# Sample products in three parts behind the own tiles, and a turn of convolved rows moved ahead of partial products

**Profile.** The page is one execution under the profiler, slowest core; times in us unless marked ns, Lnnn a source line. Parts: engine busy times, 40 slices in busy tenths (PEclk is TensorE's granted clock), DMA queues, the critical chain, the costliest instruction groups (busy, mean ns, idle before and its releaser), DMA issues. The chain is left out here.

```text
span 1352.0 us, 46649 instructions; the slowest of 8 cores (1327.3 to 1352.0 us)
## 1 busy us (share of the span) xinstructions
PE 1172.5 (87%) x21075; PEld 1024.5 (76%) x21075; DVE 603.3 (45%) x1343; ACT 468.6 (35%) x994; POOL 279.2 (21%) x296
## 2 busy tenths in 40 slices
PE   2599998898999999999999999789977572799866
PEld 2588898788999999999999999467666562567644
DVE  3743554554453543535535321234327534636444
ACT  3634334333334333243333321332144320515522
POOL 0240341341231312403124100010004302200111
PEclk9798899999999999999999999899977565678869
DMA  7521123112112021120210214363000002844531
GB/s 206 154 64 35 46 51 65 34 34 64 40 44 53 31 80 49 35 80 5 78 49 34 68 30 139 85 186 112 4 5 4 7 4 75 242 153 128 163 104 64
DMA packets 76578, 98.08 MB, mean 73 GB/s; under 512 B 12771, under 2 KB 64329, under 8 KB 76246
## 3 DMA queue, kind: packets, MB, share of 16 engines
q1 hardware_dynamic: 72800, 89.72, 23.9%
q0 software_dynamic: 2272, 5.02, 1.0%
q10 hardware_dynamic: 1310, 0.37, 0.1%
HBM read 80.17 MB, written 15.48 MB: 71 GB/s over the span
## 5 line engine op out<-in xcount | busy, mean ns | idle before, releaser
L1660 PE MATMUL p_pj<-p_x_high,p_w_high 128*128 128x256 f32 x672 | 202.4, 301 | 25.2 <-DVE p_w_low L2057 24.7
L1660 PE MATMUL p_pj<-p_w_high,p_x_high 128*128 128x264 f32 (+3 forms) x704 | 219.7, 312 | 1.4 <-DVE p_w_low L2057 1.4
L1660 PE MATMUL p_pj<-p_w_low,p_x_high 128*128 128x264 f32 (+3 forms) x704 | 203.1, 288 | 0.1
L1660 PE MATMUL p_pj<-p_w_high,p_x_low 128*128 128x264 f32 (+3 forms) x704 | 202.6, 288 | 0.0
L1660 PE MATMUL p_pj<-p_x_high,p_w_low 128*128 128x256 f32 x672 | 190.6, 284 | 0.0
L1660 PE MATMUL p_pj<-p_x_low,p_w_high 128*128 128x256 f32 x672 | 190.4, 283 | 0.0
L1660 PEld LDWEIGHTS p_pj<-p_x_high,p_w_high 128*128 128x128 f32 x672 | 128.4, 191 | 28.7 <-issue 24.9
L1660 PEld LDWEIGHTS p_pj<-p_w_high,p_x_high 128*128 128x128 f32 (+1 forms) x704 | 131.8, 187 | 10.4 <-DVE p_w_low L2057 0.9
L1660 PEld LDWEIGHTS p_pj<-p_w_low,p_x_high 128*128 128x128 f32 (+1 forms) x704 | 132.3, 188 | 3.3
L1660 PEld LDWEIGHTS p_pj<-p_w_high,p_x_low 128*128 128x128 f32 (+1 forms) x704 | 132.3, 188 | 3.0 <-issue 0.2
L1660 PEld LDWEIGHTS p_pj<-p_x_low,p_w_high 128*128 128x128 f32 x672 | 128.7, 192 | 0.6
(11 more groups left out here) (653 smaller groups left out, 2361.1 us busy)
## 6 DMA issues: line engine op xcount, KB each, us to landing
p_x_raw<-in_x_fm SPq DMA_DIRECT2D x32, 512.0 KB, 6.3
p_x_rows<-in_x_rows SPq DMA_DIRECT2D x16, 1024.0 KB
work<-in_w_in SPq DMA_DIRECT2D x8, 1024.0 KB, 10.8
work<-in_w_in SPq DMA_DIRECT2D x12, 512.0 KB, 7.1
att_rows<-p_rows SPq DMA_DIRECT2D x20, 256.0 KB, 3.6
wo<-in_w_out SPq DMA_DIRECT2D x6, 512.0 KB, 7.8
c_kT<-att_rows SPq DMA_DIRECT2D x10, 256.0 KB, 4.7
work<-in_x_fm SPq DMA_DIRECT2D x2, 1024.0 KB, 11.2
```

The costliest lines, as they stand in the source:

```text
L1660: last = mm(out, lhs[a], rhs[b], start=start and n == 0, stop=stop and n == 2)
```

**Starting point.**

| what | value |
|---|---|
| time, median of 3 runs | 1361.21 us (1348.07 to 1380.81) |
| the profiled execution's time | 1354.19 us |
| its span, slowest core (core 3) | 1352.0 us |
| spans of the 8 cores | 1327.3 to 1352.0 us |
| PE busy | 1172.5 us, 87% |
| DVE busy | 603.3 us, 45% |
| ACT busy | 468.6 us, 35% |
| POOL busy | 279.2 us, 21% |

**Reference program.**

```python
h = _rms(x, norm_w[layer]).astype(dt)
p = h @ w_in[layer]
...
y_a, k_rows, v_rows = _mixer_attn(a_q, a_k, a_v, a_g, kv)
y_b, conv_new, sd_new = _mixer_delta(b_qkv, b_g, b_beta, b_a, conv_prefix, s_delta, ...)
y_c, sh_new = _mixer_hgrn(c_q, c_f, c_i, c_g, lower_bounds[layer], s_hgrn, hgrn_norm_w[layer])
y_d, pool_new = _mixer_pool(d_x, d_g, pool_prefix, start_pos, pool_w[layer], pool_scale[layer])
y = jnp.concatenate([y_a, y_b, y_c, y_d], axis=-1) @ w_out[layer]
x = x + y
...
out = _rms(x, final_norm_w).astype(dt)
```

**Change tried.** In the sample's program the turns of the gates (`qcT_ps`) and of the convolved rows (`back_ps`) come ahead of the first four units of partial products, and units 4 to 7 move one place on. A small table of weights is loaded to 8 partitions in place of 128, and three small operations on it work on 8 partitions. In the last program the 56 sample matmuls, in one block before own tile 2, are split: those of rows 2, 0 and 1 before tile 2, of 3 and 4 before tile 3, of 5, 6 and 7 behind tile 3. The chain of the sample (add, squares, total, root, norm, store) comes behind those of the tiles, except that the norm of tile 3 stands between its parts.

```diff
-            load(small[:, :], io["mixer_w"].broadcast_to([P, 2 * D + BW + 2 * H]))
+            load(small[0:R, :], io["mixer_w"].broadcast_to([R, 2 * D + BW + 2 * H]))
...
                 settled()
-                products(0, 1, 2, 3)
-
                 need(pe, "sg_ready", ch)
                 need(pe, "R_read", ch)
                 heads_to_fm(c[3], sig[:, 1, :], "qcT_ps")
...
                 done(last, "back_ps")
-                products(4, 5)
+                products(0, 1, 2, 3)
 
                 settled()
 
                 need(pe, "kC_ready", ch)
                 need(pe, "gcol_tm", ch)
                 heads_to_fm(c[4], zf, "kcT_ps")
-                products(6, 7)
+                products(4, 5)
 
                 need(pe, "qcT_ready", ch)
                 need(pe, "kcT_ready", ch)
                 each_head(c[4], R, lambda h: kcT[:, h, :], lambda h: qcT[:, h, :], "cprod_ps")
+                products(6, 7)
...
-            do_act(ealog[:, :], ealog[:, :], ACT.Exp).then_inc(setup, 1)
+            do_act(ealog[0:R, :], ealog[0:R, :], ACT.Exp).then_inc(setup, 1)
...
-            V.tensor_scalar(pscale[:, :], pscale[:, :], 0.5, None, M).then_inc(setup, 1)
+            V.tensor_scalar(pscale[0:R, :], pscale[0:R, :], 0.5, None, M).then_inc(setup, 1)
...
             turn_attended(3)
-
-            sample_products(*range(LATE_K, KD))
-            sample_products(*range(LATE_K)).then_inc(s_prod, 1)
-
+            sample_products(2, 0, 1).then_inc(raw_read, 1)
             for half in range(2):
                 own_products(2, half, 0, 1)
-            pe.wait_ge(sq_ready, 3)
-            mm(o_ps[:, 2 * P:2 * P + 1], same_row, rstd[:, NT, 0:1], start=True, stop=True).then_inc(tot_ps, 1)
+            sample_products(3, 4)
             for half in range(2):
                 own_products(3, half, 0, 1)
+            sample_products(5, 6, 7).then_inc(s_prod, 1)
+            pe.wait_ge(sq_ready, 5)
+            mm(o_ps[:, 2 * P:2 * P + 1], same_row, rstd[:, NT, 0:1], start=True, stop=True).then_inc(tot_ps, 1)
...
             rms(1, rstd[:, 1, 0:1], 1)
+            for n in (2, 3):
+                square_sum(n)
+                act.wait_ge(sq_ready, n + 1)
+                rms(n, rstd[:, n, 0:1], n)
             act.wait_ge(zs_ready, 1)
             do_act(squares_s, xs[:, :], ACT.Square, accum_out=rstd[:, NT, 0:1]).then_inc(sq_ready, 1)
-            square_sum(2)
             act.wait_ge(tot_ps, 1)
-            rms(NT, o_ps[:, 2 * P:2 * P + 1], 2)
-            act.wait_ge(sq_ready, 4)
-            rms(2, rstd[:, 2, 0:1], 3)
-            square_sum(3)
-            act.wait_ge(sq_ready, 5)
-            rms(3, rstd[:, 3, 0:1], 4)
+            rms(NT, o_ps[:, 2 * P:2 * P + 1], NT)
...
             attended_rest(3)
+            add_total(2)
+            dve.wait_ge(raw_read, 1)
+            norm(1, 1)
+            add_total(3)
+            norm(2, 2)
             dve.wait_ge(xs_in, 16 * 2 * (P // RQ))
             dve.wait_ge(s_prod, 1)
             tt(xs[:, :], s_ps[:, 0:QUARTER], xs[:, :], A).then_inc(zs_ready, 1)
-            add_total(2)
-            norm(1, 1)
-            add_total(3)
-            dve.wait_ge(rstd_ready, 3)
+            norm(3, 3)
+            dve.wait_ge(rstd_ready, NT + 1)
             stt(xs[:, :], xs[:, :], rstd[:, NT, 2:3], finalw_s[:, :], M, M).then_inc(outs_ready, 1)
-            norm(2, 3)
-            norm(3, 4)
...
-            store(0)
-            store(1)
+            for n in range(NT):
+                store(n)
             pool.wait_ge(outs_ready, 1)
             for j in range(P // RQ):
                 pool.dma_start(io["out_s"][:, j * QUARTER:(j + 1) * QUARTER], xs[j * RQ:j * RQ + TS, :])\
                     .then_inc(out_s, 16)
-            for n in range(2, NT):
-                store(n)
```

More of the change, by code:

```diff
@@ L869, in _ @@
             dve.wait_ge(loads, n_loads * 16)
-            V.tensor_scalar(pscale[:, :], pscale[:, :], 0.5, None, M).then_inc(setup, 1)
-            V.tensor_scalar(gatew[:, :].rearrange("p (n a d) -> p n a d", n=2, a=H),
-                            norm_ws.rearrange("p (n d) -> p n d", n=2).unsqueeze(2).broadcast_to([P, 2, H, D]),
+            V.tensor_scalar(pscale[0:R, :], pscale[0:R, :], 0.5, None, M).then_inc(setup, 1)
+            V.tensor_scalar(gatew[0:R, :].rearrange("p (n a d) -> p n a d", n=2, a=H),
+                            norm_ws[0:R, :].rearrange("p (n d) -> p n d", n=2).unsqueeze(2).broadcast_to([R, 2, H, D]),
                             0.5, None, M).then_inc(setup, 1)
@@ L4107, in finish @@
          y3_in, y3_ps, y3_high, y3_low, x3_in, late_high, late_low,
-         ys_in, xs_in, ys_ps, ys_ready, as_ps, as_ready, s_prod, zs_ready, tot_ps, outs_ready,
+         ys_in, xs_in, ys_ps, ys_ready, as_ps, as_ready, raw_read, s_prod, zs_ready, tot_ps, outs_ready,
          stats_in, top0_ready, top_ready, diff_ready, wgt_ready, dens_ready, sum_ready, inv_ready, wn_ready,
@@ L4113, in finish @@
             v_done masked sel_ps o_ready y3_in y3_ps y3_high y3_low x3_in late_high late_low ys_in xs_in ys_ps
-            ys_ready as_ps as_ready s_prod zs_ready tot_ps outs_ready stats_in top0_ready top_ready
+            ys_ready as_ps as_ready raw_read s_prod zs_ready tot_ps outs_ready stats_in top0_ready top_ready
             diff_ready wgt_ready dens_ready sum_ready inv_ready wn_ready scaled pair_ready num_ready yA_ready att_ps
@@ L4194, in sample_products @@
                             last = mm(s_ps[of_group(j), 0:QUARTER], ysT[:, k, :], w[:, j * QUARTER:(j + 1) * QUARTER],
-                                      start=(k == LATE_K and n == 0), stop=(k == LATE_K - 1))
+                                      start=(k == LATE_K and n == 0), stop=(k == KD - 1 and n == 1))
                 return last
```

**Predicted.** TensorE was taken to bound both places in part. Load 0.5 to 1 us, turns 1, wait 1.5, clock 2 and last program 1.5 summed to about 7 us, giving 1354 us, likely 1341 to 1368.

**Effect.** Change in run time: -0.5%.

| | before | changed |
|---|---|---|
| time, median of 19 runs each | 1348.07 us | 1338.84 us (1335.58 to 1344.31) |
| ratio, with 95% interval | | 0.995 (0.9935 to 0.9966) |
| mean span of a core over the runs | 1336.3 us (28 runs, on the chip of the first experiments) | 1328.9 us (19 runs) |
| the profiled execution, its slowest core | 1352.0 us (core 3) | 1336.8 us (core 1) |
| PE busy on that core | 1172.5 us | 1162.9 us |

The two medians of the table hold all runs and are 9.2 us apart; the ratios, the mean spans and the medians of the experiments leave out executions in which one die ran at a lower clock. By the ratio the gain is 6.7 us (0.5% of 1348). The kernel is faster, by less than 2%. The profiled execution of before is a long one of its kind: 1354.19 us beside a median of 1348.07.

What follows compares the result with a forecast made beforehand.

Steps and rivals of the forecast that it cites:

- The level from which the time was counted: Base of the whole forecast: a median of 1361 us from three runs 33 us apart, giving 1354 us.
- The sum, about 7 us faster: Whole kernel: all terms together take off about 7 us; faster by over 2% had chance 0.03, within 2% 0.95.
- The turns in front of the first products fit into the 1.24 us idle that is there, and save 1 us: Sample's program: turns moved ahead fit the idle before the first partial product; about 1 us less on TensorE.
- The rows come back 5 us earlier, and the 1.58 us wait for the normed rows goes: Sample's program: rows return about 5 us earlier, so TensorE's 1.58 us wait for normed rows should go; 1.5 us.
- The fall of the clock goes with it, 8 us at most, 2 counted: Behind that wait, 21 us at granted clock 0.51; if the idle brought it, up to 8 us gained, 2 counted.
- The narrower load, 0.5 to 1 us: Sample's program start: TensorE's first work waits for the small table; loading 8 rows, not 128, saves 0.5 to 1 us.
- The last program, 1.5 us: Last program: tile 3's chain ends 2.5 us earlier; the sample's small stores end last but land sooner; 1.5 us off.

Runs made afterwards that it cites:

- the first experiments: Four follow-ups: old order put back, gap filled in the kernel before, idle put in, gates' turn put back; the kernel before beside them: median 1347.76 us.

**Why the prediction was right in its sum and wrong in its time.**

The main cause of the gain is the new order of TensorE in the sample's program, which puts two turns ahead of the first partial products. It took away the 1.6 us in which TensorE idled before the turn of the normed rows, and with that the fall of the granted clock to its lower level (0.51 of full, 1.2 GHz of 2.4) that stood behind the idle, for up to 41 us on a core. The stretch of partial products went from a mean of 52.5 us (47.0 to 61.2 by core) to 43.9 us (42.6 to 45.1). The order alone, with nothing else changed, gave a ratio of 0.9966 (0.9935 to 0.9997), 4.6 us, where the whole change beside it gave 6.9. With the old order put back in the changed kernel only 1.8 us of the gain were lost by the ratios; the intervals overlap, so the order's share of the whole is known to a few us only. That the idle was the cause is shown by a run with the old order in which eight useless matmuls filled it: no core's clock fell there, the stretch was 46.0 us, and the kernel was 0.53% faster than before while doing more. Not every idle brings a fall: one of 1.2 to 1.5 us put near that place in the changed kernel brought none on any of 8 cores.

Point by point:

- **The level from which the time was counted: wrong, and this put the time outside the range.** The prediction took its 7 us off a median of 1361 us, that of three runs which lay 33 us apart, and said 1354 us, 1341 to 1368. Over 19 runs the kernel before has a median of 1348.07 us; the same 7 us off that give 1341, and 1338.84 was measured. The lowest of the three runs (1348.07) was nearer to the kernel's time than their median.
- **The sum, about 7 us faster: near, and in part by luck.** The ratio gives 6.7 us, the two medians 9.2. But two terms of it were too small, the clock by about 4 us and the load by about 1, and the turns in front, counted as 1 us saved, cost 2.8: misses of nearly the same size that went opposite ways.
- **The turns in front of the first products fit into the 1.24 us idle that is there, and save 1 us: wrong.** The reason given was that VectorE makes their input before the low parts which end that idle. That is true of the convolved rows, but the turn of the gates writes a bank which VectorE must have read first (`R_read`), and this read stands in its list behind the low parts of the last tile and of one weight row. TensorE waited 2.98 us for it, and the first product came 17.7 us after the first transpose in place of 14.9. With the turn of the gates put back behind the first four units, the products began after 14.9 us again.
- **The rows come back 5 us earlier, and the 1.58 us wait for the normed rows goes: right in what it gave.** The turn of the convolved rows came 16.6 us after the first transpose in place of 20.3 (means over the cores), 3.7 us earlier and not 5, and that was enough: in the changed kernel nothing idles before the turn of the normed rows.
- **The fall of the clock goes with it, 8 us at most, 2 counted: the mechanism right, the size too small.** The stretch of products lost 8.6 us on the mean; 1.6 of them are the idle itself and about 1 the turns that moved out of it, so about 6 are the clock. The clock's records agree: the lower level lasted 14.5 us less on the mean core (3.4 in place of 17.9), and with a matmul of 512 columns every 0.43 us in place of 0.23 that makes 6.7 us, an estimate. The Trainium skill's page "TensorE: Matmul & The Clock Gate", section "HAM oscillation — how this bites in real kernels", tells of kernels whose waits throttle the clock, so that the work behind each wait runs slow. The trace agrees in kind, with 0.97 before the idle and 0.51 for 42 us behind it on the slowest core of the run with the old order; the waits there are waits for transfers and longer than the 1.57 us here. By the section "What's actually happening" of the same page the point at which the clock rises also differs from run to run for one and the same kernel. Here that point differed between cores that do the same: measured from it, the same idle ended after 5.8 to 7.6 us, and the stretch took 45.7 to 61.2 us.
- **The narrower load, 0.5 to 1 us: under-sized.** It is 12.2 KB in place of 196.0 KB, and from the last own matmul to the first transpose it took 22.2 us in place of 24.1, means over five and three traces: 1.9 us.
- **The last program, 1.5 us: right.** From its first matmul to the end it took 56.9 us in place of 58.4 (means of five and three traces). As predicted, the sample's four small stores now come last, behind the last big one.

The stretches add up: 8.6 us less for the products, 2.8 more in front of them, 1.9 less for the load and 1.5 less in the last program are 9.2 us, the distance of the medians; the ratio gives 6.7.

There is one more effect that a sum of terms for one core doesn't hold. The time is that of the slowest of 8 cores. The fall hit the cores unequally, and the slowest stretch shrank by 16 us (61.2 to 45.1) while the best shrank by 4 (47.0 to 42.6). Over the runs the slowest core lay 9.9 us above the mean one before (28 runs), 7.9 us in the changed kernel (19 runs) and 7.8 us with the order alone (12 runs), so this seems to be worth about 2 us. It is not the rule for each execution: in the profiled one of before the core with the stretch of 61.2 us had a span of 1341.9 us, and another had 1352.0.

**What to carry to other kernels.**

When a stretch of a profile shows TensorE busy at half its full clock, look at what it did just before the fall: here an idle of 1.6 us cost about four times its length. Such an idle is taken away by an order that makes the awaited chain start earlier, and a cheap way to price it first is to fill it with matmuls that nobody reads. Before a turn is moved ahead, follow every wait that it brings along, also the one for its output bank. And where three runs of the base lie over 2% apart, the forecast of a time should start nearer to the fastest of them, with a range as wide as they are.

**What the hardware showed that was not expected.**

- With the old order, on 16 cores of two traces, the clock fell behind the 1.6 us idle on 12. By the clock's records the idle had ended 5.8 to 6.8 us after the rise on these, and 6.9 to 7.6 us after it on the four that kept the clock. With the turn of the gates put back, idles of 1.9 to 2.0 us were followed by the fall where they ended 5.2 and 5.8 us after the rise, and not where they ended 4.8 and 8.4 us after it. An idle of 1.2 to 1.5 us that ended 4.0 to 5.4 us after the rise, with unbroken matmuls behind it, brought no fall on any of 8 cores.
- How long the lower level lasted differed widely: from under 4 us (1158.3 to 1161.8 on core 3 of the changed kernel with the old order) to 41 us (1172.2 to 1213.1 on core 0 of the same run), on work that was the same.
- Between its two levels the matmul of 512 columns went from 0.43 to 0.23 us start to start, a factor of 1.8 and not 2. The Trainium skill's page "TensorE: Matmul & The Clock Gate", section "Wait — 56ns, not 53.3ns?", has 426.7 and 215.7 ns for it; the trace agrees at the lower level and shows more at the upper one.
- The clock also fell late in the products, behind small matmuls of 64 columns and with no idle in the records, in both orders: on 5 of 8 cores before and 2 of 8 with the old order put back, on 4 of 8 cores of the changed kernel, 3 of 8 when it was run once more, 7 of 8 with the order alone, none with the gap filled in the old order. In the changed kernel the products with such a fall took 44.7 to 45.1 us, the others 42.6 to 43.0. Of the 17.9 us at the lower level before, 12.8 belong to the early fall and 5.1 to this late one; the new order took the early one away. What brings the late one is open.
